# The order of the weight units behind k and v in a streamed decoder layer

### Which function is being tuned?

```python
def _block(x, c, past_k, past_v, ssm_h0, conv_buf, lp):
    mod = jax.nn.silu(c) @ lp['w_ada'] + lp['b_ada']
    sh1, sc1, g1, sh2, sc2, g2 = jnp.split(mod[:, None, :], N_MOD, axis=-1)
    h = x * (1.0 + sc1) + sh1
    q, k, v, u, ga, gb = jnp.split(h @ lp['w_in'], cuts, axis=-1)
...
    att = _stick_breaking(q, k_all, v_all, lp['sb_bias'], n_ctx).reshape(bsz, t, ATT_W)
    y_s, h_last = _s5(u, ssm_h0, ...)
    y_s = jax.nn.gelu(y_s)
    y_s = y_s * jax.nn.sigmoid(y_s @ lp['w_glu'] + lp['b_glu'])
    merged = jax.nn.sigmoid(ga) * (att @ lp['w_att_br']) + jax.nn.sigmoid(gb) * (y_s @ lp['w_ssm_br'])
    x = _layernorm(DN_ALPHA * x + (1.0 + g1) * (merged @ lp['w_out']), lp['ln1_g'], lp['ln1_b'])
    h2 = x * (1.0 + sc2) + sh2
    up = h2 @ lp['w_up']
...
    f = (jax.nn.gelu(gate) * val) @ lp['w_down']
    x = _layernorm(DN_ALPHA * x + (1.0 + g2) * f, lp['ln2_g'], lp['ln2_b'])
```

### What does the change do?

`WIDE_GAPS` holds, for each of the 8 k units and then the 8 v units, how many narrow units of the list `rest` follow it. The eight numbers of k summed to 42 and now sum to 50, those of v to 42 and now 34. The list `rest` and its order stay, as do the number of units and all work on them; the last narrow units behind v stay in the same places, but for the last v unit, which stands one place later.

```diff
 ADA_AND_GATES = "aaagagaaaaagagagagagag"
-WIDE_GAPS = (5, 5, 5, 7, 4, 5, 5, 6, 5, 5, 5, 5, 5, 6, 5, 6)
+WIDE_GAPS = (7, 6, 6, 7, 6, 6, 6, 6, 4, 4, 4, 4, 4, 5, 4, 5)
 ADA_LATE = 2
```

### What did one profiled run look like?

How to read it: one execution, slowest core, us unless ns; L and a number is a source line. 1 busy time by engine, 2 the same in 40 slices (tenths; PEclk the granted TensorE clock), 3 DMA queues, 4 the chain that set the end, 5 groups by cost and what they waited for, 6 DMA issues and landing times.

```text
span 1114.6 us, 12247 instructions; the slowest of 8 cores (1091.6 to 1114.6 us)
## 1 busy us (share of the span) xinstructions
PE 853.0 (77%) x4198; PEld 295.2 (26%) x4198; DVE 215.4 (19%) x681; ACT 95.7 (9%) x184; POOL 173.4 (16%) x336
## 2 busy tenths in 40 slices
PE   1598889999999988988897666666666666656664
PEld 0032223334444343323442121111211112111111
DVE  0102110002112452100311133222222222200022
ACT  0000000002112002000411000000000000000000
POOL 1684000204639601002100000000000000000000
PEclk9989988888889999999899996999999999999998
DMA  9999998899889999999999999999999999999992
GB/s 289 344 330 343 341 339 260 255 335 332 283 272 321 330 339 334 336 343 335 330 338 340 345 337 343 340 333 347 338 333 344 343 334 342 340 342 335 341 341 78
DMA packets 52459, 360.15 MB, mean 323 GB/s; under 512 B 6600, under 2 KB 6872, under 8 KB 10416
## 3 DMA queue, kind: packets, MB, share of 16 engines
q1 hardware_dynamic: 48096, 345.12, 91.5%
q0 software_dynamic: 3152, 10.88, 3.3%
q10 hardware_dynamic: 1152, 3.39, 1.0%
HBM read 357.41 MB, written 1.95 MB: 322 GB/s over the span
## 4 chain that ended last, share of the span: by engine, by line
DMA 57%; PE 37%; DVE 2%; issue 2%; ACT 1%; POOL 1%; SPq 0%; DVEq 0%; ACTq 0%; POOLq 0%
DMA ring<-w_up 23%; PE bank L667 13%; DMA ring<-w_down 12%; DMA ring<-w_win 11%; PE bank L690 10%; DMA ring<-w_ada 6%; DMA ring<-w_out 4%; PE bank L686 4%; PE bank L672 2%; DMA ring<-w_att 1%; PE bank L702 1%; PE bank L741 1%; PE bank L785 1%; POOL cx L548 1%; PE bank L765 1%
## 5 line engine op out<-in xcount | busy, mean ns | idle before, releaser
L690 PE MATMUL bank<-ring,h2T 128*48 128x512 f32 x704 | 170.9, 603 | 93.0 <-DMA ring<-w_up 92.0
L667 PE MATMUL bank<-ring,hT 128*128 128x512 f32 x384 | 190.8, 655 | 14.5 <-DMA ring<-w_win 11.1
L686 PE MATMUL bank<-ring,c_sil 128*2 128x512 f32 x768 | 111.0, 677 | 45.8 <-DMA ring<-w_ada 43.8
L690 PE MATMUL bank<-ring,fT 128*40 128x512 f32 x352 | 84.2, 596 | 44.9 <-DMA ring<-w_down 44.8
L667 PEld LDWEIGHTS bank<-ring,hT 128*128 128x128 f32 x384 | 78.3, 209 | 121.1 <-issue 121.1
L877 ACT ACTIVATE rows<-bank 128x512 f32<-128x512 f32 x74 | 44.1, 596 | 688.6 <-PE bank L690 480.1
L690 PEld LDWEIGHTS bank<-ring,h2T 128*48 128x48 f32 x704 | 45.6, 123 | 203.9 <-issue 203.9
L690 PE MATMUL bank<-ring,h_own 128*48 128x512 f32 x320 | 82.0, 648 | 7.5 <-DVE h_own L1014 4.0
L620 POOL COPY conv_out<-ext 128x8 f32<-128x8 f32 x22 | 4.2, 191 | 424.0 <-DVEq L1033 424.0
L702 PE MATMUL bank<-consts_s,rows 128*128 128x128 f32 x296 | 50.0, 293 | 9.5 <-ACT rows L877 8.8
L702 PEld LDWEIGHTS bank<-consts_s,rows 128*128 128x128 f32 x296 | 32.1, 144 | 76.0 <-issue 76.0
(11 more groups left out here) (297 smaller groups left out, 577.7 us busy)
## 6 DMA issues: line engine op xcount, KB each, us to landing
ring<-w_ada SPq DMA_DIRECT2D x96, 1024.0 KB, 18.5
ring<-w_up SPq DMA_DIRECT2D x88, 1024.0 KB, 22.9
ring<-w_win SPq DMA_DIRECT2D x64, 1024.0 KB, 17.2
ring<-w_down SPq DMA_DIRECT2D x43, 1024.0 KB, 22.6
ring<-w_out SPq DMA_DIRECT2D x16, 1024.0 KB, 22.4
ring<-w_ssm SPq DMA_DIRECT2D x8, 1024.0 KB, 15.9
ring<-w_att SPq DMA_DIRECT2D x8, 1024.0 KB, 19.2
ring<-w_glu SPq DMA_DIRECT2D x4, 1024.0 KB, 25.6
```

Of the source, the lines that this page charges most:

```text
L667: t.matmul(wide_bank(i, tt)[:], hT[:, kk, tt * P:(tt + 1) * P], cols, start=(kk == 0), stop=(kk == KD - 1))
L686: last = t.matmul(acc[k * QUAD:k * QUAD + 2, :], c_sil[:, kk, :], cols, start=(u == 0), stop=(u == count - 1))
L690: last = t.matmul(acc[rows_, :], a[:, kk, :], cols, start=(kk < 2), stop=(u == count - 1 and k >= KU - 2))
```

### How long did it take before?

| | before |
|---|---|
| median of 3 runs | 1116.25 us (1100.82 to 1118.9) |
| profiled execution, time | 1116.2 us |
| profiled execution, span of its slowest core (core 4) | 1114.6 us |
| spans of the eight cores | 1091.6 to 1114.6 us |
| PE busy | 853.0 us, 77% |
| HBM read | 357.41 MB |
| chain that ended last | DMA 57%, PE 37% |

### Did it help?

The edit cost 1.2% of the run time.

| | before | changed |
|---|---|---|
| median of 20 runs | 1114.7 us (1098.96 to 1130.38) | 1124.08 us (1114.53 to 1139.82) |
| ratio | 1 | 1.0117, 95% interval [1.0079, 1.0154] |
| profiled execution, time | 1116.2 us | 1117.55 us |
| profiled execution, span of its slowest core | 1114.6 us (core 4) | 1115.9 us (core 6) |
| spans of the eight cores | 1091.6 to 1114.6 us | 1098.4 to 1115.9 us |

The medians in this table are over all 20 executions and lie 9.4 us apart, 0.8%. The two profiled executions lie closer together than the medians do; what they show is where each core's stream waits.

The account below looks back on a forecast made before the run. The prediction took TensorE to bound the k part and the weight stream the v part. Up to 8 us gained in k, with 2 to 4 given back in v, made about 5 us net: 1111 us, 8 times in 10 between 1099 and 1124.

Parts of the forecast that it names:

- In the k part the kernel is bound by TensorE: K part: TensorE, not the weight stream, sets the pace; three full windows lose 17.5 us of streaming.
- The stream gains up to 8 us: K part: one wide unit fewer among the first 50 makes TensorE about 8 us sooner, so the stream gains up to that.
- That just fits: V part: 125 us of TensorE work at full clock fits within 129 us of stream time for 42 units.
- the 2 to 4 that the prediction took off for stalls: V part: stalls in the denser stretch should give back 2 to 4 us of the gain.
- The other side: V part: density draws the clock to 0.81, 125 us become some 150, and the kernel ends near 1128 us.

### Why the prediction missed

The prediction said 1111 us, 5 faster; the time was 1124.08 against 1114.7, 9 slower, just outside the range of 1099 to 1124. The k part is the stretch with the 8 k units, the v part that with the 8 v units; a narrow unit costs TensorE a fraction of what they do. "The stream loses" is time against a steady 340 GB/s.

- **"In the k part the kernel is bound by TensorE": right for the core it was read from.** TensorE was full there and the stream at 255 to 283 GB/s. But that core's clock was 0.81 there. Core 0 of the same execution, at full clock, lost only 9.4 us at 167 to 390 us, against 27.1. The k part was the limit because of where the low clock fell.
- **"The stream gains up to 8 us" in the k part: mis-sized.** One wide unit less among the first 50 went with a loss 5 us smaller on a core at 0.81 there (27.1 to 22.0) and half a microsecond smaller at full clock (9.4 to 8.9), each one core of one execution.
- **"That just fits": the step that failed.** The work of the v part was put at 125 us for 129 of stream, and at full clock that was near: one v unit, four narrow ones and a turn took 14.05 us for 15.4 us of stream, and the cores lost about 3 us more in all, within the 2 to 4 that the prediction took off for stalls. But the sum used the v part's clock of one core in one execution as if it belonged to the v part: it took a k unit's prompt matmuls at 8.66 us, their time at 0.81, and a whole v unit at 7.9, its time at full clock. At 0.81 the same group takes 17.06 us.
- **The other side** was named: a v part drawn down to 0.81, ending near 1128 us. It was taken as the exception. That the density draws the clock down is not shown; that the two met is. The time is set by the slowest of eight cores, in four pairs whose clocks fell separately in these traces, so one pair in the bad case is enough.
- **Left out: what stands behind the v part.** The backlog of the v part meets the attention steps. Core 6 of the changed kernel, its slowest, streams at 324 GB/s at 560 to 720 us, the slowest core before at 341: 7.5 us, over a quarter of the 25.8 that it loses from 390 us on.

The main cause: the v part was made so dense in TensorE work that it no longer keeps up with the stream once the clock is 0.81, and the backlog lasts past the attention steps. One v unit, four narrow ones and a turn take 17.06 us there for 15.4 us of stream. On such a core the stream lost 18.3 us at 390 to 558 us and 7.5 at 560 to 720, where the slowest core before lost 2.0 and nothing.

That this loss arises in the v part is shown. With the v part as dense and the k part left alone, 22.1 us were lost in the v part. With two of eight prompt matmuls of each v unit left out, the changed kernel went to 0.987 [0.976, 0.999] of the kernel before, from 1.012 [1.008, 1.015], and the old order only to 0.997 [0.991, 1.003]. With three of the eight doubled, full-clock cores of the new order ended 6.4 us after those of the old over all executions (1105.6 and 1099.2 us), where on another chip they were not apart without it.

That it makes up the whole of the slowdown is argued and not shown. The same core lost 7.4 us at 167 to 390 us where the slowest core before lost 27.1, so it lost 33.2 us in all against 28.6, and another core of the same execution before lost 31.8. With the dense v part alone the median was 1121.03 us beside 1121.75. With the change made twice as large two of five executions took 1109 us, less than any of the 13 of the kernel before beside them. What speaks for a net price is one chip, with 4 executions of the changed order and 23 of the old: cores with about one long stretch at 0.81 ended at 1118.4 us in the changed order (9 cores) and at 1104.6 in the old (19), cores at full clock at 1100.1 and 1100.7. How the 9 us of the medians divide between the price of a dense v part at 0.81 and how often the low clock falls there stays open; the old order with 0.81 in its v part was never seen.

The Trainium skill, "TensorE: Matmul & The Clock Gate", section "Seeing it yourself", describes a third state of the clock at 13/16, 81.2% of full speed, which a current limit puts on a whole die once three of its cores run dense matmuls. The level agrees with the 0.81 of these windows. The extent doesn't: in one execution of the changed kernel core 0 was at 0.81 at 167 to 223 us while core 2 of the same die was at 1.00, and pairs of cores went together. The same section advises to plan all-core dense matmul at that level and not at full clock; by that rule the v part, 17.06 us for 15.4 of stream, would have been forecast as too dense.

### What carries over to other kernels?

Where heavy units are spread through a stream, each stretch has to fit at the lowest clock that any trace shows, with room, and not at the clock that one core had there: a part read as having room at 1.00 had none at 0.81. Read all cores before summing; the slowest core's page shows one draw of the clock, and the metric takes the worst of four pairs. Leave light units between dense work and a chain of dependent steps: with 13 narrow units behind the last v unit instead of 5 nothing was lost at 560 to 720 us, and 21.6 instead of 25.8 us from 390 us on. Before pricing a change by one profile, see whether it only moves a loss: here the worst cores of the two profiles lost 31.8 and 33.2 us.

### What did the runs show of the hardware?

- The granted clock of 0.81 came in one long stretch on most of the cores that had it, such as from about 162 to 324 us on core 0 of the changed kernel, and on pairs (0 and 1, 2 and 3, and so on) rather than on dies. 1.00 is the 2.4 GHz level; 0.81 lies between it and the 1.2 GHz one.
- Where the stretch fell differed between pairs of one execution and between executions; between chips it differed how many pairs had one. The same kernel had a median of 1121.75 us in one comparison and 1107.26 in another.
- Cores at full clock hardly feel the order: 1098.3 against 1101.2 us in two profiles of one chip, 1100.7 against 1100.1 over all executions there. Cores with about one long stretch at 0.81 ended at 1104.6 us in the old order and at 1118.4 in the new.
